# Two decoder layers on one core: last-chunk state work, the third output block, per-bank signals and the first weight load changed

## The edit

- Start: the first weight piece is loaded as two halves (row blocks 0 to 3 and 4 to 7), ScalarE rounds, and VectorE splits, both front tiles by half; twelve filler matmuls are put ahead of the first norm. The positions are loaded by SyncE's queue with the small parameters.
- VectorE splits tiles 5 to 7 ahead of the rotary angles, and 8 to 11 behind them.
- Behind the last chunk neither the RWKV scan nor the GLA scan computes a new state.
- Output block 3 moves from behind RWKV chunk 3 to between the mean's and the variance's sum of the group norm; block 4 and 5 follow the variance's sum.
- The last output block, and the last down product of the dense mixer, signal every finished bank, and VectorE adds bank by bank.

```diff
 def load(j, src, n):
     if j >= RING:
         used(j - RING)
+    if j == 0:
+        sp.dma_start(ring[:, 0, 0:n // 2], src[:, 0:n // 2]).then_inc(S("rows_loaded"), 16)
+        sp.dma_start(ring[:, 0, n // 2:n], src[:, n // 2:n]).then_inc(S("slot0_loaded"), 16)
+        return
...
 if n == 0:
-    for i in range(FRONT[0]):
-        round_tile(0, i)
+    act.wait_ge(S("rows_loaded"), 16)
+    round_front(0)
+    loaded(act, 0)
+    round_front(1)
...
+def round_front(q):
+    a(front_rows(tile_high[:, 0:2, :, :], q), front_ring(ring, q), ACT.Copy).then_inc(S("tile_rounded"), 1)
...
+def split_front(q):
+    dve.wait_ge(S("tile_rounded"), q + 1)
+    tt(front_ring(ring_low, q), front_ring(ring, q), front_rows(tile_high[:, 0:2, :, :], q),
+       ALU.subtract).then_inc(S("tile_split"), 1)
...
 pe.wait_ge(S("eps_set"), 1)
+hold(12, cols=P)
...
+split_tiles(l, 5, 6, 7)
 if l == 0:
+    dve.wait_ge(S("par_loaded"), 112)
     rotary_angles()
-split_tiles(l, 5, 6, 7, 8, 9, 10, 11)
+split_tiles(l, 8, 9, 10, 11)
...
 # TensorE, RWKV scan
-for p in range(RP):
-    cc = slice(p * P, (p + 1) * P)
-    mm(bank[4][:, cc], tokm[rows, 1, t, cc], uu[rows, t, cc], start=True, stop=False)
-    last = mm(bank[4][:, cc], tokm[rows, 2, t, cc], tokm[rows, 3, t, cc], start=False, stop=True)
-last.then_inc(S("ds_done"), 1)
-out_block(l, n)
+if n < NCH - 1:
+    (the same, indented)
...
 # TensorE, GLA scan
-for p in range(GP):
+for p in range(GP if n < NCH - 1 else 0):
     cc = slice(p * P, (p + 1) * P)
     last = mm(bank[6][:, cc], ktok[rows, t, cc], gv[rows, t, cc], start=True, stop=True)
...
 # VectorE
-    if n < 3:
+    if n < 2:
         gla_state(n + 1)
...
 def group_norm(l):
     hold(3, 3)
     head_sum("ro_taken", l + 1, "mean_done", 2, flat(tmpC))
+    out_block(l, 3)
+    head_sum("cen_ready", l + 1, "var_done", 3, flat(tmpB))
     out_block(l, 4)
-    head_sum("cen_ready", l + 1, "var_done", 3, flat(tmpB))
     out_block(l, 5)
...
 # TensorE, blocks 6 and 7
-if i == 7:
+    if i == 7 and m % 2:
+        last.then_inc(S("wout_used"), 1)
...
 # VectorE
-add_residual("wout_used", NCO * (l + 1), OUT_BANKS)
+for i, b in enumerate(OUT_BANKS):
+    dve.wait_ge(S("wout_used"), l * NOUT + NCO + i)
+    add_residual(i, b)
...
 # TensorE, dense down product
+    if type(c) is int and c == FT - 1 and m in (1, 3, 5):
+        last.then_inc(S("last_down"), 1)
...
-    add_residual("down_done", FT)
+    for i in range(4):
+        if i < 3:
+            dve.wait_ge(S("last_down"), i + 1)
+        else:
+            dve.wait_ge(S("down_done"), FT)
+        add_residual(i, i)
```

More of the change, by code:

```diff
@@ L93 @@
 NCI, NCO = len(CHUNKS), len(OUT_K)
+NOUT = NCO - 1 + 4
 LAYER_LOADS = (NCI + NCO + FT, NCI + NCO)
@@ L325, in out_high, with front_rows, front_ring @@
             return out_high0[:, 2 * i:2 * i + 2, 1, :] if i < 2 else out_high2[:, i - 2, :, :]
+        def front_rows(x, q):
+            return x.rearrange("p n k c -> p k n c")[:, 4 * q:4 * q + 4, :, :]
+        def front_ring(x, q):
+            return wslot(0, CHUNK_W[0], x)[:, 4 * q:4 * q + 4, 0:2 * P].rearrange("p k (n c) -> p k n c", n=2)
         def loaded(eng, j):
@@ L337, in moe_turn, with wslot @@
             return 16 * (c // MRING + 1) + (16 * (MOE0 // RING) if c % MRING < RING else 0)
-        def wslot(j, w):
-            return ring[:, j % RING, 0:KB * w].rearrange("p (k c) -> p k c", k=KB)
+        def wslot(j, w, x=ring):
+            return x[:, j % RING, 0:KB * w].rearrange("p (k c) -> p k c", k=KB)
         def slot(s):
@@ L377, in load_small @@
             def load_small():
+                sp.dma_start(tmpA[:, 0, :].bitcast(I32), pos.partition_broadcast(P)).then_inc(S("par_loaded"), 16)
                 sp.dma_start(lor[:, :, :], lora).then_inc(S("par_loaded"), 16)
@@ L389, in used @@
                 elif i < NCI + NCO:
-                    sp.wait_ge(S("wout_used"), l * NCO + i - NCI + 1)
+                    sp.wait_ge(S("wout_used"), l * NOUT + (1, 2, NOUT)[i - NCI])
                 else:
@@ L445, in _ @@
         def _(pool):
-            pool.dma_start(tmpA[:, 0, :].bitcast(I32), pos.partition_broadcast(P)).then_inc(S("pos_loaded"), 16)
-            pool.wait_ge(S("par_loaded"), 96)
+            pool.wait_ge(S("par_loaded"), 112)
             for l in range(2):
@@ L519, in project_front @@
             def project_front(l):
-                pe.wait_ge(S("tile_split"), l * NST + FRONT[l])
+                if l:
+                    pe.wait_ge(S("tile_split"), l * NST + FRONT[l])
                 for i, rows in enumerate(ROW_GROUPS):
@@ L524, in project_front @@
                     for k in rows:
+                        if l == 0 and k % 4 == 0:
+                            pe.wait_ge(S("tile_split"), k // 4 + 1)
                         for n in range(FRONT[l]):
@@ L674, in rwkv_scan @@
                     tk = slice(n * CH, (n + 1) * CH)
-                    pe.wait_ge(S("state_ready"), l * (NCH + 1) + n + 1)
+                    pe.wait_ge(S("state_ready"), l * NCH + n + 1)
                     for p in range(RP):
@@ L682, in rwkv_scan @@
                     pe.wait_ge(S("u_chunk"), l * NCH + n + 1)
-                    for p in range(RP):
-                        cc = slice(p * P, (p + 1) * P)
-                        mm(bank[4][:, cc], tokm[rows, 1, t, cc], uu[rows, t, cc], start=True, stop=False)
-                        last = mm(bank[4][:, cc], tokm[rows, 2, t, cc], tokm[rows, 3, t, cc], start=False, stop=True)
-                    last.then_inc(S("ds_done"), 1)
-                    out_block(l, n)
+                    if n < NCH - 1:
+                        for p in range(RP):
+                            cc = slice(p * P, (p + 1) * P)
+                            mm(bank[4][:, cc], tokm[rows, 1, t, cc], uu[rows, t, cc], start=True, stop=False)
+                            last = mm(bank[4][:, cc], tokm[rows, 2, t, cc], tokm[rows, 3, t, cc], start=False, stop=True)
+                        last.then_inc(S("ds_done"), 1)
+                        out_block(l, n)
                 pe.wait_ge(S("pair_taken"), l * 8 + 8)
@@ L795, in gla_scan @@
                     hold(n + 2, 1, T)
-                pe.wait_ge(S("gstate_ready"), l * (NCH + 1) + n + 1)
+                pe.wait_ge(S("gstate_ready"), l * NCH + n + 1)
                 for p in range(GP):
@@ L800, in gla_scan @@
                        skip_group_check=True)
-                for p in range(GP):
+                for p in range(GP if n < NCH - 1 else 0):
                     cc = slice(p * P, (p + 1) * P)
                     last = mm(bank[6][:, cc], ktok[rows, t, cc], gv[rows, t, cc], start=True, stop=True)
-                last.then_inc(S("gds_done"), 1)
+                if n < NCH - 1:
+                    last.then_inc(S("gds_done"), 1)
             def gla_inside(l):
@@ L821, in gla_norm @@
                 pe.wait_ge(S("go_squared"), l + 1)
-                pe.wait_ge(S("gstate_ready"), (l + 1) * (NCH + 1))
+                pe.wait_ge(S("gstate_ready"), (l + 1) * NCH)
                 mm(bank[6][:, :], blk, gU[:, 0:512], start=True, stop=True)
@@ L856, in out_block @@
                               stop=(i == KB - 1), skip_group_check=True)
-                if i == 7:
+                    if i == 7 and m % 2:
+                        last.then_inc(S("wout_used"), 1)
+                if i in (2, 5):
                     last.then_inc(S("wout_used"), 1)
@@ L1146, in _ @@
                 if l == 0:
-                    pe.wait_ge(S("par_loaded"), 96)
+                    pe.wait_ge(S("par_loaded"), 112)
                 rotary(l, 0)
@@ L1347, in _ @@
                     act.wait_ge(S("first_loaded"), 16)
-                    act.wait_ge(S("par_loaded"), 96)
+                    act.wait_ge(S("par_loaded"), 112)
                 for u in range(4):
@@ L1618, in take_result @@
                         if e + 1 == NE:
-                            act.wait_ge(S("last_down"), b + 1)
+                            act.wait_ge(S("last_down"), 3 + b + 1)
                         a(yrow_high[0:CAP, b * 512:(b + 1) * 512], bank[6 + b][0:CAP, :], ACT.Copy,
@@ L1723, in _ @@
                 link(v.memset(ypad[:, :, 0:1], 0.0))
-                split_tiles(l, *range(EARLY if l else 0, FRONT[l]))
-                if l == 0:
+                def split_front(q):
+                    dve.wait_ge(S("tile_rounded"), q + 1)
+                    tt(front_ring(ring_low, q), front_ring(ring, q), front_rows(tile_high[:, 0:2, :, :], q),
+                       ALU.subtract).then_inc(S("tile_split"), 1)
+                if l:
+                    split_tiles(l, *range(EARLY, FRONT[l]))
+                else:
+                    split_front(0)
+                    split_front(1)
                     dve.wait_ge(S("first_loaded"), 16)
@@ L1743, in _ @@
                 split_tiles(l, *range(FRONT[l], HIGHS))
-                if l == 0:
-                    dve.wait_ge(S("pos_loaded"), 16)
```

(22 more changed lines are left out.)

## The program it belongs to

```python
for layer in range(DEPTH):
    u = rms_norm(h, mix_norm_g[layer])
    proj = u @ w_in[layer]
    # three mixers side by side: RWKV-7 (4 heads), softmax attention (6), gated linear attention (6)
    o_rwkv, v_first = rwkv7_group(y_rwkv, ...)
    o_att = dilated_attention_group(y_att, positions)      # rotary on the first 16 of 64 dims
    o_gla = gla_group(y_gla, ...)
    h = h + concatenate([o_rwkv, o_att, o_gla]) @ w_out[layer]
    u = rms_norm(h, ffn_norm_g[layer])
    h = h + (swiglu(u, ...) if layer % 2 == 0 else moe_swiglu(u, ...))
return rms_norm(h, final_norm_g)

# RWKV-7, one token: state -> output; then a group norm of each head (mean, variance)
state = state * w_t + (state @ a_t) * b_t + v_t * k_t
out   = state @ r_t
# GLA in chunks of 64: the state that a chunk leaves is read by the next chunk only
def step(state, inp):
    kv_n, decay_n = inp
    return state * decay_n[..., None] + kv_n, state
```

## Where the time went without the edit

| part | value |
|---|---|
| median of 3 executions | 1658.08 us |
| profiled execution | 1657.54 us, span 1655.4 us |
| TensorE matmuls (PE) busy | 1624.3 us, 98% of the span |
| VectorE (DVE) busy | 1255.4 us, 76% |
| ScalarE (ACT) busy | 1020.4 us, 62% |
| share of TensorE in the chain that ended last | 94% (DVE 3%, ACT 1%, DMA 1%) |
| granted clock of TensorE, mean | 0.996 |

### Profiler output for the unedited kernel

The page is one execution under the profiler, slowest core; times in us unless marked ns, Lnnn a source line. Parts: engine busy times, 40 slices in busy tenths (PEclk is TensorE's granted clock), DMA queues, the critical chain, the costliest instruction groups (busy, mean ns, idle before and its releaser), DMA issues.

```text
span 1655.4 us, 31740 instructions
## 1 busy us (share of the span) xinstructions
PE 1624.3 (98%) x13002; PEld 1466.4 (89%) x13002; DVE 1255.4 (76%) x1809; ACT 1020.4 (62%) x1606; POOL 21.6 (1%) x25
## 2 busy tenths in 40 slices
PE   7999999999999999999999999999999999999997
PEld 7789889999977988998999989998999999998996
DVE  6745565554663656988979998979998979998996
ACT  5534343443544345777777777777777777777775
POOL 0002000000000200000000000000000000000000
PEclk9999999999999999999999999999999999999999
DMA  7430135444433015999999999999999999999992
GB/s 273 154 107 36 39 115 191 176 174 183 166 116 140 3 44 222 356 372 364 345 340 355 357 363 357 354 330 361 363 363 363 350 335 356 355 360 361 351 363 93
DMA packets 40967, 430.65 MB, mean 260 GB/s; under 512 B 4944, under 2 KB 5072, under 8 KB 6016
## 3 DMA queue, kind: packets, MB, share of 16 engines
q1 hardware_dynamic: 40784, 428.59, 69.2%
q0 software_dynamic: 48, 0.13, 0.1%
HBM read 427.66 MB, written 1.05 MB: 259 GB/s over the span
## 4 chain that ended last, share of the span: by engine, by line
PE 94%; DVE 3%; ACT 1%; DMA 1%; issue 0%; DVEq 0%; SPq 0%; ACTq 0%
PE bank L1060 38%; PE bank L1074 19%; PE bank L914 7%; PE bank L508 5%; PE bank L941 4%; PE bank L497 3%; PE bank L846 2%; PE bank L1129 1%; PE bank L474 1%; PE bank L1111 1%; PE bank L854 1%; PE bank L1040 1%; PE bank L528 1%; PE bank L468 1%; PE bank L614 1%; DVE ring_low L1712 1%
## 5 line engine op out<-in xcount | busy, mean ns | idle before, releaser
L1060 PE MATMUL bank<-w_high,x_low 128*96 128x256 f32 x1792 | 502.1, 280 | 0.0
L1060 PE MATMUL bank<-w_high,x_high 128*96 128x256 f32 x1792 | 501.2, 280 | 0.5 <-ACT x_high L1590 0.5
L2154 DVE TENSOR_TENSOR ring_low<-ring,w_high 128x1024 fp32r<-128x1024 f32 x256 | 301.3, 1218 | 26.2 <-ACT w_high L1565 25.4
L1060 PEld LDWEIGHTS bank<-w_high,x_high 128*96 128x96 f32 x1792 | 290.4, 162 | 16.3 <-issue 0.6
L1060 PEld LDWEIGHTS bank<-w_high,x_low 128*96 128x96 f32 x1792 | 290.1, 162 | 0.0
L1060 PE MATMUL bank<-ring_low,x_high 128*96 128x256 f32 x1024 | 287.7, 281 | 0.0
L1565 ACT ACTIVATE w_high<-ring 128x1024 fp32r<-128x1024 f32 x256 | 256.2, 1054 | 0.0
L2154 DVE TENSOR_TENSOR lent_low<-lent,w_high 128x1024 fp32r<-128x1024 f32 x192 | 225.6, 1214 | 9.1 <-ACT w_high L1565 9.1
L1060 PE MATMUL bank<-lent_low,x_high 128*96 128x256 f32 x768 | 215.7, 281 | 0.0
L1565 ACT ACTIVATE w_high<-lent 128x1024 fp32r<-128x1024 f32 x192 | 192.4, 1056 | 0.0
L1060 PEld LDWEIGHTS bank<-ring_low,x_high 128*96 128x96 f32 x1024 | 165.7, 162 | 8.7
(11 more groups left out here) (347 smaller groups left out, 3138.5 us busy)
## 6 DMA issues: line engine op xcount, KB each, us to landing
ring<-in_moe SPq DMA_DIRECT2D x128, 1536.0 KB, 8.6
lent<-in_moe SPq DMA_DIRECT2D x96, 1536.0 KB, 8.7
ring<-in_ffn SPq DMA_DIRECT2D x22, 1536.0 KB, 6.5
ring<-in_w_in SPq DMA_DIRECT2D x18, 1536.0 KB, 6.2
ring<-in_w_out SPq DMA_DIRECT2D x4, 1536.0 KB, 6.3
ring<-in_w_out SPq DMA_DIRECT2D x2, 1024.0 KB, 4.8
ring<-in_w_in SPq DMA_DIRECT2D x2, 576.0 KB, 3.6
cst<-in_const SPq DMA_DIRECT2D x1, 1136.5 KB, 14.8
```

What stands on the lines that cost most here:

```text
L1060: last = mm(bank[4 + par][0:CAP, 0:2 * P], x_parts[e // 2 % 2][x][:, 4 * q + k, e % 2, :], w[y], start=(q + k + x + y == 0), stop=(q == 1 ...
L2154: tt(half(low_slot(c % MRING), q), half(slot(c % MRING), q), w_high[:, c % 2, q, :], ALU.subtract).then_inc(S("low_ready"), 1)
```

## A guess before measuring

TensorE, 98% busy with 94% of the chain of waits, was taken as the bound. Terms 1.1 + 1.2 + 2 x 0.86 + 2 x 2.5 + 1.4 + 1.4 + 0.75 = 12.6 us gave 1645.5 us, range 1641 to 1650.

## Measured

The kernel now needs 1.1% less time.

The changed kernel took 1639.83 us (median of four executions, 1639.19 to 1640.57 us), against 1658.51 us before (1655.34 to 1659.06 us): 18.7 us less, ratio 0.989, 95% interval 0.9878 to 0.9902. The forecast was 1645.5 us, range 1641 to 1650 us: the right way, but the gain was half as large again as forecast. The profiled execution took 1639.91 us.

The account below looks back on a forecast made before the run.

Parts of the forecast that it names:

- The expert stage passes a gain on: Expert stage: untouched and keeps TensorE fed, so a gain ahead of it should reach the end of the kernel.
- The start: First load: with halves, only one rounding and one split follow the load instead of two 1.2 us splits; about 1.1 us.
- The angles hold back tile 5: Input projection, layer 0: rotary angles delay tile 5's split to 32.94 us; TensorE could go on at about 31.7; 1.2 us.
- Tile 8 comes about when it is needed: Input projection, layer 0: the angles, moved later, then delay tile 8, which still comes about when needed; no gain or loss priced.
- The group norm: Group norm: 0.9 us of state product and 1.6 us of TensorE waiting ahead of block 6 go, 2.5 us each layer.
- Bank-wise adds: Add and square leave the path: 1.4 us ahead of the dense mixer, 1.4 behind it, 0.75 ahead of the router.
- The last GLA product: GLA scan: the last state product, which nobody reads, goes in each layer; 0.86 us a layer.

## Review

### Why the prediction was right in direction and too small

The main cause of the gain is that TensorE no longer waits ahead of the expert stage: of the 17.3 us by which the profiled execution got shorter, 12.2 us are waits that the change filled, shortened or removed, 3.7 us are products that are no longer computed, and some 1.4 us are clock. The expert stage itself did not change, and what was won before it was still there at the end of the span. By the traces the change falls into four parts of like size, 16.0 us together:

- the start with the order of tiles and angles, 3.9 us;
- the state products behind the last chunks, 3.7 us (0.74 + 0.86 us for the GLA scans of the two layers, and 1.07 us for each RWKV scan);
- output block 3 in the group norm, 4.1 us;
- the residual adds bank by bank, 4.25 us.

Runs that undid one piece each show the third and fourth part, the pieces of the first, and, against the kernel before, the RWKV product; the GLA products were not put back by themselves and are read from the two traces. Clock dips fell on other places in the two profiled executions.

Step by step:

- **The expert stage passes a gain on.** Right: 17.34 us where it begins, 17.3 us at the end.
- **The start, forecast as 1.1 us for loading, rounding and splitting by halves.** This is the step that failed. The first projection started 3.3 us sooner (13.16 instead of 16.48 us), because two parts of the change that the sum put at nothing did more than the one it priced. Loading the positions by SyncE's queue let the weights land 2 us sooner: with the positions back on GpSimd's queue the rate between 6 and 7 us was 123 GB/s instead of 406, the second half was rounded from 11.49 instead of 9.49 us, the late part of the projection (48 matmuls that start at 47.22 us in the changed kernel) came 1.3 us later, and the kernel took 1642.68 us instead of 1639.83 us. And the twelve fillers sped up the first norm on TensorE, which without them took 6.10 us instead of 3.72 us; ScalarE then waited 2.08 us for the norm, the same 48 matmuls came 1.1 us later, and the kernel took 1642.29 us. The halves, with one transfer in their place, cost 0.6 us in the trace and 0.8 us in time (1640.67 us).
- **The angles hold back tile 5, 1.2 us, added to the start's term.** The wait was seen rightly, the adding was not. The angles need constants that land at about 24.2 us in either kernel, so an earlier start alone reaches the wait sooner and gains nothing. With the splits of tiles 5 to 7 put back behind the angles, and all else of the start kept, the kernel took 1646.64 us, 6.8 us more; TensorE waited 3.74 us for tile 5, its granted clock then fell to 0.50, and the 48 matmuls came at 51.90 us, 0.8 us later than before the change. Together the start and the order are worth 3.9 us by the traces, where 2.3 us were forecast.
- **Tile 8 comes about when it is needed.** Right: TensorE waited 0.45 us for it, and this is where the earlier start is cut short.
- **The group norm, 2.5 us in each layer (0.9 us of state product, 1.6 us of waiting).** Mechanism right, size low: 3.1 us in each layer. The state product was taken as 0.88 us and was worth 1.07 us. With block 3 back in its old place the stretch from the start of the last chunk to the norm grew from 23.15 to 25.20 us in each layer, 2.05 us, and the kernel took 1644.59 us. Of these 2.05 us, 0.23 us are that blocks 6 and 7 take 6.91 instead of 7.14 us when TensorE comes to them without a pause.
- **Bank-wise adds, 1.4, 1.4 and 0.75 us.** Right in place, low in size: 1.70, 1.69 and 0.86 us. Ahead of the dense mixer the norm itself also shrinks, from 3.73 to 3.47 us, when it follows without a pause. With all four banks awaited the kernel took 1645.76 us.
- **The last GLA product, 0.86 us a layer.** Right: 0.74 us in layer 0; in layer 1 the product of 0.86 us is gone from the chain.

Against the sum of 12.6 us, the terms were short by 1.6 us at the start, 1.2 us in the two group norms and 0.7 us in the bank-wise adds, and 0.1 us too large in the GLA products: 16.0 us. The rest, up to the 18.7 us between the medians, is not found in any stage that the change touched. Some 1.4 us are clock in the profiled pair, and the interval of the ratio (0.9878 to 0.9902) spans 16.3 to 20.2 us. Executions with the same mean granted clock, 0.998, took 1655.56, 1656.41 and 1656.52 us with the kernel before and 1639.74 and 1639.91 us with the changed one: 15.7 to 16.8 us apart. A gain of 16.0 us from 1658.1 us would have been 1642.1 us, inside the range of 1641 to 1650 us; the measured time lies 1.2 us below it. So the terms that were too small moved the time towards the edge of the range, and a rest that is in part clock carried it over. Whether the change itself makes the dips rarer is open.

The Trainium skill, page "TensorE: Matmul & The Clock Gate", section "What's actually happening", says that the array starts in a throttled state and that activity releases it. The durations agree: the same sixteen norm matmuls took 6.10 us as the first work of TensorE and 3.72 us behind the fillers, although the granted clock is recorded as 1.00 in both. The page "DMA: Bandwidth & Descriptors" of the Trainium skill, section "Issuing engine by pattern", gives simple loads to SyncE and calls its kind of issue generally faster than GpSimd's. Here the positions' own transfer was not faster on SyncE's queue, where it was issued behind the large loads (landed 16.6 us after issue, 7.9 us on GpSimd's); the gain was that of the weights beside it.

### What to carry to other kernels

When a change has several small parts at one place, price every one, also a moved transfer or a few fillers, and put them on one time line: which input is last changes with each part, so their gains are neither what each would bring alone nor a plain sum. Here the three pieces of the start cost 1.3, 1.1 and 0.6 us when undone one at a time and the order 4.7 us, and together they brought 3.9 us. A small load on GpSimd's queue can take the rate from the large one that everything waits for, as the positions did here. A product that depends on nothing recent is best kept for the place where the engine would wait for others; a signal for each finished bank then takes the add and the square off the path.

### What the runs showed of the hardware

- A transfer of 128 KB (the positions) on GpSimd's queue, beside the big loads on SyncE's, cut the total rate from 451, 410, 406 and 436 GB/s to 391, 299, 123 and 219 GB/s in the four microseconds from 4 us on, and delayed the weights by 2 us. Before the change the same four numbers were 446, 283, 188 and 152 GB/s. Why so few bytes weigh so much was not tried.
- With the splits of tiles 5 to 7 behind the angles TensorE stood idle for 3.74 us, and its granted clock was then 0.86, 0.50 and 0.78 in the three stretches of 2 us that followed: the wait cost 1.5 us more than itself.
- Between 570 and 590 us the granted clock dips in some executions and not in others: 0.73 and 0.76 before the change, 0.83 and 1.00 after it, and 1.00 throughout without the fillers. With block 3 in its old place, and with the splits behind the angles, it was 1.00 there too, but dipped in layer 0's scan instead (0.63 from 172 to 176 us, 0.60 from 176 to 180 us). What sets a dip off was not found. The profiled span of the kernel without the fillers was 1638.2 us, like the changed kernel's 1638.1 us, while its input projection ran 1.1 us later. A single profile cannot tell 1 us of change from a dip.
